# The first two row tiles of a streaming encoder layer take the projection weights group by group

**Profile.** One profiled execution on the slowest core, in us unless ns is written; L12 is line 12 of the kernel. 1 busy time (PEld: TensorE's weight loads), 2 busy tenths in 40 slices (PEclk: granted clock), 3 DMA queues, 4 the chain that ended last, 5 costly groups with the idle time before them and its releaser, 6 DMA issues.

```text
span 2124.5 us, 45606 instructions; the slowest of 8 cores (2107.0 to 2124.5 us)
## 1 busy us (share of the span) xinstructions
PE 2006.8 (94%) x16910; PEld 1108.5 (52%) x16910; DVE 1009.0 (47%) x1889; ACT 1178.5 (55%) x2250; POOL 212.0 (10%) x295
## 2 busy tenths in 40 slices
PE   3899999998999999998888899999999999999997
PEld 1566666665566656665454444444444444444444
DVE  2566666665556656566554433334242433332322
ACT  2677777768888888887788332323232323232322
POOL 2222332221011111100101000000000000000000
PEclk9999999999999999999999999999999999999999
DMA  8532333325364565541819725050405041323211
GB/s 295 152 103 100 112 107 108 101 91 98 88 112 92 109 119 101 100 82 61 171 58 187 140 51 124 16 120 7 118 20 119 21 102 38 85 55 85 50 43 41
DMA packets 138740, 200.70 MB, mean 94 GB/s; under 512 B 76896, under 2 KB 97696, under 8 KB 137632
## 3 DMA queue, kind: packets, MB, share of 16 engines
q1 hardware_dynamic: 97680, 162.13, 26.1%
q0 software_dynamic: 40848, 35.66, 12.3%
HBM read 164.39 MB, written 60.49 MB: 106 GB/s over the span
## 4 chain that ended last, share of the span: by engine, by line
PE 85%; DMA 6%; DVE 3%; ACT 2%; issue 2%; SPq 1%; POOL 0%; DVEq 0%; ACTq 0%; POOLq 0%
PE ps L976 21%; PE ps L963 21%; PE ps L772 10%; PE ps L950 10%; PE ps L994 6%; PE ps L763 6%; PE ps L865 5%; DMA s_wst<-win 2%; ACT s_PT L1023 1%; DMA x1s<-s_xre 1%; PE ps L899 1%; PE ps L999 1%; PE ps L744 1%; PE ps L876 1%; DVE s_accS L1481 1%
## 5 line engine op out<-in xcount | busy, mean ns | idle before, releaser
L1023 ACT ACTIVATE s_PT<-ps,s_k_btab 128x1024 bf16<-128x1024 f32 (+1 forms) x544 | 567.8, 1087 | 105.1 <-PE ps L994 85.7
L963 PE MATMUL ps<-s_fT,s_Wup 128*128 128x512 bf16 (+1 forms) x2304 | 456.5, 360 | 10.2 <-DVE s_accS L1481 6.2
L976 PE MATMUL ps<-s_Wdn,s_upT 128*128 128x512 bf16 (+1 forms) x2112 | 457.9, 379 | 0.0
L950 PE MATMUL ps<-s_KV,s_PT 128*128 128x130 bf16 x4224 | 338.2, 223 | 19.2 <-DVE s_accS L1481 18.0
L963 PEld LDWEIGHTS ps<-s_fT,s_Wup 128*128 128x128 bf16 x2304 | 210.0, 99 | 253.9 <-issue 14.1
L976 PEld LDWEIGHTS ps<-s_Wdn,s_upT 128*128 128x128 bf16 (+1 forms) x2112 | 207.5, 98 | 248.7 <-issue 0.7
L1178 ACT ACTIVATE s_rst<-ps 128x512 f32<-128x512 f32 (+1 forms) x288 | 159.2, 556 | 285.6 <-PE ps L963 281.9
L950 PEld LDWEIGHTS ps<-s_KV,s_PT 128*128 128x128 bf16 x4224 | 249.6, 98 | 122.6 <-issue 117.2
L1541 DVE TENSOR_TENSOR s_upT<-s_rst 128x512 bf16<-128x512 f32 (+1 forms) x288 | 183.5, 640 | 251.1 <-ACT s_rst L1178 249.7
L772 PE MATMUL ps<-s_Win,s_hT 128*128 128x512 bf16 (+1 forms) x1056 | 250.5, 386 | 18.3 <-POOL s_Win L1592 15.0
L994 PE MATMUL ps<-s_qT,s_KV 64*128 64x256 bf16 (+1 forms) x2176 | 211.8, 273 | 13.0 <-ACT s_PT L1023 10.3
(11 more groups left out here) (168 smaller groups left out, 1790.4 us busy)
## 6 DMA issues: line engine op xcount, KB each, us to landing
s_xin<-xp SPq DMA_DIRECT2D x32, 512.0 KB, 3.7
s_x1r<-x1s SPq DMA_DIRECT2D x32, 512.0 KB, 6.6
s_xres<-x1s SPq DMA_DIRECT2D x32, 512.0 KB, 6.5
yp<-s_yf SPq DMA_DIRECT2D x32, 512.0 KB, 3.7
s_wst<-win SPq DMA_DIRECT2D x5, 2048.0 KB, 27.8
s_xre<-xp SPq DMA_DIRECT2D x19, 512.0 KB, 3.7
x1s<-s_xre SPq DMA_DIRECT2D x19, 512.0 KB, 3.3
kp<-s_kf SPq DMA_DIRECT2D x32, 256.0 KB, 3.5
```

Source lines behind the costliest of these rows:

```text
L950: ins = pe.matmul(bank[6 + qt][:, s * VW:(s + 1) * VW], lhsT=pt[:, s, q0:q0 + 128], rhs=Vat(h, 2 * m + t), start=m == 0 and t == 0 and s == 0,
L963: ins = pe.matmul(bank[b][:, 0:ntk], lhsT=Wup[:, kc, c_ * 128:(c_ + 1) * 128], rhs=fT[gp % 2][:, kc, 0:ntk], start=kc == 0, stop=kc == 7, ...
L976: ins = pe.matmul(bank[b][0:nt, :], lhsT=upT[:, c_, kk * 128:kk * 128 + nt], rhs=Wdn[c_ // 8][:, c_ % 8, n * 512:(n + 1) * 512], start=c_ ...
L1023: act.activation(out=PT[n % NPT][:, :, 0:w], in_=ps[:, 2 + 2 * sl:4 + 2 * sl, 0:w], func=AF.Exp, bias=C["btab"][:, bi:bi + 1])._wait_ge(S[ ...
```

**Old kernel.**

| | us |
|---|---|
| median of 3 runs | 2131.44 |
| lowest and highest | 2125.17, 2133.6 |
| profiled execution, its own time | 2126.0 |
| span in the profile, slowest core (core 7) | 2124.5 |
| spans of the eight cores | 2107.0 to 2124.5 |
| TensorE busy | 2006.8 (94%) |
| ScalarE busy | 1178.5 (55%) |
| VectorE busy | 1009.0 (47%) |
| GpSimd busy | 212.0 (10%) |

**Reference program.**

```python
h = rms(x, g_pre_mix)
z = h @ w_in
q_g, k_g, v_g, r_g, a_g, q_d, k_d, v_d = jnp.split(z, SPLITS, axis=-1)
gate = jax.nn.log_sigmoid((a_g @ w_gate_up + b_gate)) / GLA_TAU
S_new, o_g = gla_scan(S0, qg, kg, vg, gate)      # S_t = diag(a_t) S_{t-1} + k_t^T v_t, o_t = q_t S_t
o_g = rms(o_g, g_gla_out) * jax.nn.silu(rg)
# differential attention of q_d, k_d, v_d gives o_d
x = x + rms(concat(o_g, o_d) @ w_out, g_post_mix)
x = x + rms(jnp.square(jax.nn.relu(rms(x, g_pre_ffn) @ w_ff_up)) @ w_ff_down, g_post_ffn)
```

**Modification.** It replaces the start of the front's event list, for row tiles 0 and 1, with a list written by hand. The loop now starts at tile 2, and places U2 of tile 0 no more. The WL events are put in by the same rule as before, ahead of the first event that uses their group.

```diff
 def front_events():
 
-    ev = [("XA", 0), ("XB", 0), ("T", 0)]
-    for i in range(NT + 1):
+    ev = [("XA", 0), ("XB", 0), ("T", 0), ("A", 0), ("QK", 0), ("C", 0), ("XA", 1), ("SC", 0), ("EX", 0), ("XB", 1), ("DB", 0),
+          ("T", 1), ("KT", 0), ("F", 0), ("A", 1), ("QK", 1), ("C", 1), ("SC", 1), ("EX", 1)]
+    ev += [("V", 0), ("V", 1)]
+    ev += [("R", 0), ("RA", 0), ("RB", 0), ("R", 1), ("RA", 1), ("RB", 1)]
+    ev += [("K2", 0), ("K2", 1), ("KV", 0)]
+    ev += [("Q2", 0), ("Q2", 1), ("U", 0), ("U2", 0), ("O", 0), ("DB", 1), ("OM", 0), ("OR", 0), ("KT", 1), ("F", 1), ("OB", 0)]
+    ev += [("V2", 0), ("XA", 2), ("V2", 1), ("XB", 2), ("T", 2)]
+    for i in range(2, NT + 1):
         j = i - 1
-        seq = [("A", i), ("XA", i + 1), ("QK", i), ("C", i), ("KV", j), ("SC", i), ("EX", i), ("V", i), ("U", j), ("U2", j),
+        seq = [("A", i), ("XA", i + 1), ("QK", i), ("C", i), ("KV", j), ("SC", i), ("EX", i), ("V", i), ("U", j),
                ("O", j), ("DB", i), ("OM", j), ("XB", i + 1), ("SA", i), ("R", i), ("RA", i), ("OR", j), ("K2", i), ("RB", i),
                ("OB", j), ("Q2", i), ("KT", i), ("F", i), ("T", i + 1), ("V2", i)]
         for kind, o in seq:
-            if 0 <= o <= NT and (kind != "U2" or o == 0):
+            if o <= NT:
                 ev.append((kind, o))
     return ev
```

**Effect.** Change in run time: +0.5%.

| | before | with the change |
|---|---|---|
| median of 21 runs, us | 2129.84 | 2137.68 |
| ratio, 95% interval | | 1.005, 1.0034 to 1.0066 |
| profiled execution, its own time, us | 2126.0 | 2147.71 |
| span in the profile, slowest core, us | 2124.5 (core 7) | 2146.2 (core 6) |
| mean of the eight cores' spans in the profiled execution, us | 2115.3 | 2124.5 |

The account below looks back on a forecast made before the run. After about 77 us the front stage was taken as bound by TensorE, passing delays on one for one. The summed terms put tile 2 near 86.5 us against 76.97, 9.5 later: 2141 us, 0.45% slower, range 2133 to 2151.

Parts of the forecast that it names:

- What may be saved: Start of the front stage: tile 1's 15.7 us of work lies behind the last weight group's arrival; moving it saves up to 14 us.
- The main cause: Projection weight casts on ScalarE, VectorE and GpSimd, in program order, now stand behind two tiles' evacuations and chains; tile 2 9.5 us later.
- The sum: Estimated front-stage starts: V 37.5, R 45.6, K2 56, Q2 65, V2 77, tile 2 86.5 us, against 76.97 before.
- The stretch from Q2 to V2: Front stage, 65 to 77 us: Q2 pair 4, four VectorE steps of 0.69, DB, OM, OB 1.03, then the last cast.
- From V2 to tile 2: End of the changed stretch: V2 pair and tile 2's transpose take 9 us, starting at the low clock; tile 2 near 86.5.
- The serial gates: Ahead of K2: one Eg buffer makes both tiles' gates serial, twice ScalarE 1.95 and GpSimd 1.25, then the cast; K2 near 56.
- One for one to the end: Front stage after about 77 us: bound by TensorE, it carries any delay at 77 us to the end one for one.
- The way to the other side: Projections: back-to-back pairs keep TensorE's clock high, casts slip in earlier; last product near 66, tile 2 at 71, 2125 us.

**Why the prediction was right, and which of its terms were off.**

The forecast was 2141 us, slower by 0.45%, and the kernel took 2137.68 us, slower by 0.5% (0.34% to 0.66%). The main cause of the loss is that with the change the casts of the projection weights stand, in each engine's program order, behind the work of two tiles, and TensorE waits for them: moving these casts forward, with nothing else touched, made tile 2 begin 15.9 us sooner. That the figure came so near is in part chance: the forecast came from tile 2 beginning 9.5 us later, and it began 7.9 us later, while the ratio of the times gives 10.6 us.

- **What may be saved.** It said that tile 1's 15.7 us of work stands behind the last group's arrival, and that moving it forward could save up to 14 us. With the pairing kept and all casts moved forward, tile 2 began at 68.6 us against 76.6 before, which is 8 us. The last group had arrived by 56.5 us in the mean of the eight cores, but V2 of tile 0 started only at 60.2, since VectorE's part of the last cast, and the operands of TensorE's work ahead of V2, still stood behind VectorE's other steps, and the V2 pair with tile 2's norm and transpose took another 8.4 us behind it. The 14 was an upper bound and did not enter the sum; no kernel here came near it.
- **The main cause.** It said that casts in program order, behind two tiles' evacuations and chains, hold the projections. The runs show this: the change has waits of 4.7, 1.9, 6.4, 3.0 and 3.1 us for casts ahead of V, R, K2, Q2 and V2, and moving the five casts alone, with nothing else touched, made tile 2 begin at 68.6 us against 84.5 and took 16.6 us off the mean span of the eight cores. That kernel's median was 2118.16 us, faster than before the change (0.9907 of it by the ratio, 0.9859 to 0.9954, in a set in which before had long runs; 8.5 us by the mean spans of runs with undisturbed clocks).
- **The sum.** It put the starts of V, R, K2, Q2, V2 and tile 2 at 37.5, 45.6, 56, 65, 77 and 86.5 us. One core's trace has 37.9, 46.0, 56.1, 65.0, 76.1 and 84.9, the mean of the eight cores has tile 2 at 84.5. The delay was put at 9.5 us and is 7.9. The terms that were too large are the last two. The stretch from Q2 to V2 was put at 12 us and took 11.1 on six of the eight cores, where the Q2 pair took 2.9 us and not 4, at a granted clock of 1.00. On the other two cores the pair took 4.1 and 4.2 us, at 0.67 and 0.65, and the stretch 12.6 and 12.7 us; what decides between the two isn't shown. From V2 to tile 2 the list of terms has 9 us, its result 9.5 (86.5 less 77), and it took 8.8.
- **The serial gates.** It said that one gate buffer makes the two tiles' gates serial and puts K2 near 56 us. K2 started at 56.1 on core 6, and the trace has that order: ScalarE's gate of tile 1 waits for GpSimd's product of tile 0, and the cast follows 1.2 us after the second. With K2's cast alone taken out of that chain, tile 2 began 4.6 us sooner. What a second gate buffer would save was not run.
- **One for one to the end.** Tile 2 is 7.9 us later and the mean span of the eight cores 8.0 us longer than in the profiled execution of before, 8.1 longer than in seven further ones in which no core's clock was low. For the six other kernels, each against the changed one, the two differences agree within 0.7 us.
- **The way to the other side.** As the strongest way to a gain it named that pairs of products back to back keep the clock high. Of the 512-column pairs that came true only for R, whose pair took 3.7 us; the pairs of V, K2 and V2 took 5.1 to 6.6 us, because the waits for casts stand in front of them. With the waits filled by products whose results are overwritten, every such pair but V's on two cores took 3.7 us, and tile 2 began at 78.6 us, 5.9 us sooner and still 2.0 us later than before. So the clock carries much of the loss, but it follows from the waits: with the casts early and nothing filled, the R and K2 pairs took 3.7 us each and the V pair 3.7 to 4.8, while Q2's and V2's were still in part at the low clock (4.2 to 5.3 us and 3.7 to 6.0).
- **What stays open.** In the set in which the filled kernel was timed, before took 2120.93 to 2150.76 us. Seven of its 14 runs have cores with a granted clock of 0.969 to 0.973 and are the ones with the longer mean spans; why their clock was lower isn't known. With V's cast alone or K2's cast alone early, and with two casts moved in the order of before, only the trace and the spans of one execution exist.

The Trainium skill ("TensorE: Matmul & The Clock Gate", What's actually happening) describes a low level as the default that activity lifts. The trace agrees: granted clock 0.58 in 37.9 to 44.0 us behind 4.72 us of idle time, and 1.00 in 46 to 50 us behind 1.92 us.

**What to carry to other kernels.**

When a shared list of events drives several in-order engines, interleaving two tiles on TensorE also interleaves them on every engine, so look at what each engine must finish before the small step (a cast, a copy) that the next product waits for. Put such a preparation step at the place where its data arrives, not in front of its first user: here the same pairing of tiles cost 7.9 us with the casts late and gained 8.0 us with the casts early. Look at each engine's part of the step by itself: with the casts early GpSimd's part of the last one mostly started on the arrival of the data, and VectorE's started 2.4 us later in the mean, behind its other steps. And count an idle time of TensorE with the clock that it costs behind it.

**What the runs showed of the hardware that was not expected.**

- Removing one wait moved the low clock to the next pair. With V's cast early, K2 started 6.3 us sooner, but on core 6 the K2 pair took 6.56 us instead of 5.64 and the Q2 pair 4.21 instead of 2.88; of 6.3 us 3.9 were left at tile 2 in the mean of the cores.
- The same GpSimd cast of 128x1024 took 1.03 us at 54.95 and 1.98 us at 73.96, where a VectorE cast ran beside it from 73.66 to 75.05. The Trainium skill ("SBUF — State Buffer", Who interferes with whom) says that VectorE and GpSimd share one pair of ports that one of them holds alone; the two durations agree with it.
- The mean span of the eight cores scatters far less than the slowest core's time: over 19 runs of the changed kernel it moved by 3.7 us (2121.7 to 2125.4), the slowest core's time by 19 us (2128.8 to 2147.7). In the seven runs of before in which a core's granted clock was 0.969 to 0.973 the mean span moved too, to 2119.2 to 2131.4 us, so the clocks of the cores have to be read beside it.
